# A fused decoder layer on one core: last square before the sines, two tables filled in another place, another load order in the head

### What does this kernel compute?

```python
mod = silu(c) @ w_ada + b_ada
shift, scale, gate = split(mod, 3)
h = rmsnorm(x, g_norm) * (1 + scale) + shift          # x: 512 x 1024
proj = h @ w_in                                        # 1024 x 4096
q, k, v, z_attn, b_g, c_g, h_c, z_conv = split(proj)
q, k = rope(q, positions), rope(k, positions)          # needs a sine and a cosine table
y_attn = rmsnorm(block_sparse_attention(q, k, v), g_attn_out) * silu(z_attn)
y_conv = rmsnorm(b_g * conv3(c_g * h_c), g_conv_out) * silu(z_conv)
x = x + gate * (concat(y_attn, y_conv) @ w_out)
return rmsnorm(x, g_final)
```

### What was edited?

Five things move, all before or within the first chunks. The last x tile is squared ahead of the two sines. Between the first two modulation sums VectorE waits for its own first sum. Both table transposes stand behind the third x tile, in the place of two `keep_warm` matmuls. The cosine table goes through bank 7 (`keep_warm` takes bank 6) and is copied behind `h_hi` of chunk 0, and chunk 0 takes its products in another order, with the waits for the tables at the products that overwrite those banks. Behind the last x transpose stand five `keep_warm` matmuls of 256 columns, with waits for the first and the second sum between them, where there was one. The load of the x columns, which waits for the last square, is issued behind the weights of the third chunk instead of ahead of them.

```diff
             for j in range(KT):
                 load_raw(j, whead_d[j], HEAD_W)
+                if j == 2:
+                    sp.wait_ge(x_sq, TT)
+                    sp.dma_start(xt[:, :, XW:], xcols_d).then_inc(xc_in, 16)
...
-                if j == 1:
-                    sp.wait_ge(x_sq, TT)
-                    sp.dma_start(xt[:, :, XW:], xcols_d).then_inc(xc_in, 16)
...
             square_x(2)
+            square_x(3)
             act.wait_ge(angle, angle_steps)
             for src, dst in ((ang, sin_k), (turns, cos_k)):
...
-            square_x(3)
...
-            act.wait_ge(trig_tr, 2)
-            nc.scalar.activation(cos_t[:, :], bank(3), ACT.Copy).then_inc(trig_ok, 1)
             act.wait_ge(x_rstd, TT)
             scale_last_x(0, P)
...
+                if j == 0:
+                    act.wait_ge(trig_tr, 2)
+                    nc.scalar.activation(cos_t[:, :], bank(7), ACT.Copy).then_inc(trig_ok, 1)
                 nc.scalar.activation(h32[:, j % 2], xs, ACT.Identity, scale=gs[:, j:j + 1],
...
-                elif j:
-                    dve.wait_ge(mod_step, 2 * j + two - 1)
+                elif j or two:
+                    dve.wait_ge(mod_step, 2 * j + two - (1 if j else 0))
...
-                nc.tensor.matmul(bank(7, 0, w), ident[:, :], mask[:, 0:w], start=True, stop=True)
+                nc.tensor.matmul(bank(6, 0, w), ident[:, :], mask[:, 0:w], start=True, stop=True)
...
-                b, src = ((2, sin_k), (3, cos_k))[n]
+                b, src = ((2, sin_k), (7, cos_k))[n]
...
                         if m < TT - 1:
-                            if m == 2:
-                                table(0)
-                                table(1)
                             pe.wait_ge(x_norm, m + 1)
                         else:
-                            keep_warm(2 * P)
-                            keep_warm(P)
+                            table(0)
+                            table(1)
...
-                    pe.wait_ge(trig_ok, 2)
                     pe.wait_ge(cb_ok, 2)
                     pe.wait_ge(hhi_half, 1)
-                    order = (2, 3, 4, 5, 6, 0, 1)
+                    order = (2, 3, 4, 5, 0, 1, 6)
...
-                    if j == 0 and n == 6:
+                    if j == 0 and n == 0:
                         pe.wait_ge(hw_hi0, 2)
-                    if j == 0 and n == 0:
                         pe.wait_ge(rows_ok, 1)
+                    if j == 0 and n in (1, 6):
+                        pe.wait_ge(trig_ok, 1 if n == 1 else 2)
...
             x_tile(0)
+            keep_warm(2 * P)
+            keep_warm(2 * P)
+            pe.wait_ge(mod_step, 1)
+            keep_warm(2 * P)
+            keep_warm(2 * P)
+            pe.wait_ge(mod_step, 2)
             keep_warm(2 * P)
             for j in range(KT):
                 head_chunk(j)
```

### Where does the old version spend its time?

How to read it: one execution, slowest core, us unless ns; L and a number is a source line. 1 busy time by engine, 2 the same in 40 slices (tenths; PEclk the granted TensorE clock), 3 DMA queues, 4 the chain that set the end, 5 groups by cost and what they waited for, 6 DMA issues and landing times.

```text
span 271.8 us, 3656 instructions
## 1 busy us (share of the span) xinstructions
PE 260.7 (96%) x1268; PEld 214.2 (79%) x1268; DVE 207.8 (76%) x333; ACT 136.9 (50%) x230; POOL 117.4 (43%) x71
## 2 busy tenths in 40 slices
PE   4899999999999999999999999999999999999991
PEld 1578888888888888888888888888888888888881
DVE  5788998699998976969969666924595568997454
ACT  5774566646096434491634623546836763102342
POOL 2610000467333433083366332347667966661340
PEclk9999999999999999999999999999999999999997
DMA  6999994598504642039563112632932782000034
GB/s 241 384 412 421 407 379 161 210 331 244 221 2 154 141 168 77 4 141 351 138 180 114 45 43 77 154 80 78 273 116 77 261 355 81 0 0 2 15 140 154
DMA packets 12740, 46.43 MB, mean 171 GB/s; under 512 B 1969, under 2 KB 2481, under 8 KB 11442
## 3 DMA queue, kind: packets, MB, share of 16 engines
q1 hardware_dynamic: 12432, 45.94, 48.9%
q10 hardware_dynamic: 290, 0.27, 0.3%
HBM read 39.90 MB, written 2.10 MB: 155 GB/s over the span
## 4 chain that ended last, share of the span: by engine, by line
PE 91%; DMA 2%; ACT 2%; issue 1%; POOL 1%; SPq 0%; DVE 0%; POOLq 0%; ACTq 0%
PE ps L1084 22%; PE ps L1086 22%; PE ps L1085 22%; PE ps L1169 5%; PE ps L1256 4%; PE ps L1246 3%; PE ps L1234 3%; PE ps L1184 2%; PE ps L1192 2%; DMA xt<-in_x 2%; PE ps L1182 2%; PE ps L1190 2%; ACT x_junk L327 1%; POOL rstd L617 1%; PE ps L1176 1%
## 5 line engine op out<-in xcount | busy, mean ns | idle before, releaser
L630 POOL TENSOR_TENSOR w_lo<-raw,w_hi 128x1024 fp32r<-128x1024 f32 x29 | 75.0, 2597 | 106.5 <-ACT w_hi L349 70.3
L1084 PE MATMUL ps<-h_lo,w_hi 128*128 128x512 f32 x200 | 79.2, 396 | 0.0
L1086 PE MATMUL ps<-h_hi,w_hi 128*128 128x512 f32 x200 | 78.0, 390 | 0.0
L1085 PE MATMUL ps<-h_hi,w_lo 128*128 128x512 f32 x200 | 78.0, 390 | 0.0
L1084 PEld LDWEIGHTS ps<-h_lo,w_hi 128*128 128x128 f32 x200 | 37.6, 188 | 8.0
L1086 PEld LDWEIGHTS ps<-h_hi,w_hi 128*128 128x128 f32 x200 | 37.5, 188 | 7.9
L1085 PEld LDWEIGHTS ps<-h_hi,w_lo 128*128 128x128 f32 x200 | 37.6, 188 | 7.4
L349 ACT ACTIVATE w_hi<-raw 128x1024 fp32r<-128x1024 f32 x29 | 30.3, 1050 | 4.0 <-DMA raw<-in_wslots 4.0
L439 ACT ACTIVATE probs<-probs,rmin 128x384 f32<-128x384 f32 (+3 forms) x32 | 17.5, 550 | 13.4 <-DVE rmin L880 13.3
L890 DVE TENSOR_SCALAR probs<-probs,prec 128x384 f32<-128x384 f32 (+3 forms) x32 | 20.7, 709 | 0.3
L880 DVE CUSTOM_DVE_ANT_0 probs<-mask,ps 128x384 f32<-128x384 f32 (+3 forms) x32 | 13.4, 483 | 4.8 <-PE ps L1234 4.8
(11 more groups left out here) (154 smaller groups left out, 495.6 us busy)
## 6 DMA issues: line engine op xcount, KB each, us to landing
raw<-in_wslots SPq DMA_DIRECT2D x33, 512.0 KB, 3.4
ada<-in_ada SPq DMA_DIRECT2D x10, 1024.0 KB, 11.0
raw<-in_whead SPq DMA_DIRECT2D x8, 448.0 KB, 10.1
xt<-in_x SPq DMA_DIRECT2D x4, 512.0 KB, 5.4
ada<-in_ada SPq DMA_DIRECT2D x4, 512.0 KB, 9.1
qd<-qt SPq DMA_DIRECT2D x16, 128.0 KB, 2.4
kd<-kt SPq DMA_DIRECT2D x16, 128.0 KB, 2.3
x<-in_x SPq DMA_DIRECT2D x4, 512.0 KB, 6.7
```

The lines of the kernel that those rows point to most:

```text
L630: nc.gpsimd.tensor_tensor(lo, src[:, :], hi.bitcast(F32), ALU.subtract).then_inc(s_lo, 1)
L1084: nc.tensor.matmul(o, a_hi, b_lo, start=start, stop=False)
L1085: nc.tensor.matmul(o, a_lo, b_hi, start=False, stop=False)
L1086: return nc.tensor.matmul(o, a_hi, b_hi, start=False, stop=stop)
```

### What were the times without the change?

| | before |
|---|---|
| time, median of 3 runs | 273.66 us (273.26 to 273.84) |
| the profiled execution | 273.56 us, its span 271.8 us |
| TensorE busy | 260.7 us (96% of the span) |
| chain of work that ended last | TensorE 91% |
| mean granted TensorE clock | 0.993 |
| DMA share, 9 to 40 us of the span | 0.97 to 1.04 of the 16 engines |
| a square of an x tile, a sine (ScalarE) | 1.06 us, 0.61 us |
| VectorE's first two sums start | 10.83 us, 12.10 us (the second ends at 13.39) |
| four sine-table transposes from 10.01 us | 1.12 us |

### What happened to the run time?

Run time stayed within half a per cent, up by 0.45%.

| | before | after |
|---|---|---|
| median of 22 runs each | 273.42 us (272.89 to 274.58) | 274.96 us (272.81 to 275.94) |
| ratio | | 1.0045, 95% interval 1.0031 to 1.0059 |
| profiled execution, its span | 273.56 us, 271.8 us | 275.94 us, 274.1 us |
| first product of chunk 0 starts | 15.46 us | 17.79 us |
| rest (time of the profiled execution less that start) | 258.10 us | 258.15 us |

The change makes the kernel 0.45% slower, about 1.2 to 1.5 us. Of the 2.38 us between the two traced executions, 2.33 lie before chunk 0, so neither the other load order nor the later cosine copy costs or brings anything behind its start. Both traces of the changed kernel are from the ends of its spread; by the same rest its median of 274.96 us would go with a start near 16.8 us (an estimate).

The account below looks back on a forecast made before the run. The start of chunk 0 was taken to bound the kernel: last transpose 13.7 + 0.12 + 2.15 us of padding = 15.95 us, 0.5 us later than before, giving 274.1 us, range 273.2 to 275.3.

Parts of the forecast that it names:

- no change: Whole kernel: time within 0.2% of the kernel before, chance 0.46, against 0.40 for slower and 0.14 for faster.
- the last gate of chunk 0: Before chunk 0: five keep_warm matmuls, not h_hi, set its start near 15.95 us, 0.5 us later than before.
- the end follows the start of chunk 0: From chunk 0 on: TensorE waits only 1.1 us for the last 1/rms and 0.4 us for h_hi, both before it.
- the load order is worth nothing: Loads: what the change does to them is worth nothing, as long as no later wait opens.
- The mis-sized term: Behind the last x transpose: about 0.43 us of issue per keep_warm, 2.15 us for five.
- would add more: Stretch before chunk 0: a slower TensorE would delay the start further; no size given.
- The moment of the last x transpose: Before chunk 0: out near 13.7 us instead of 14.35, 0.65 us gained.
- the forecast's limit: ScalarE before the last x transpose: sine about 1.2 us later, its transposes and 0.67 us copy ahead of the last scaling.
- The pause and the early square: Last 1/rms on GpSimd: power before the sums or in their pause may end near 12.5 us instead of 13.8.

### Why the kernel became slower, and where the forecast was too small

The forecast was 274.1 us (273.2 to 275.3), slightly slower, with no change as the likeliest of the three outcomes. Measured: 274.96 us for 273.42, ratio 1.0045. The single figure has the right sign and the range holds, but the figure is too small by a factor of about three (0.44 us forecast, 1.2 to 1.5 measured), and the outcome held likeliest, no change, did not come.

**The main cause: padding became the last gate of chunk 0.** The forecast said that five `keep_warm` matmuls behind the last x transpose (padding, whose result nobody reads), instead of one, and not `h_hi` (the operand that ScalarE makes for chunk 0), would set the start of chunk 0. That held. With four of the five and their waits taken out of the changed kernel, it took 273.22 us, ratio 0.9993 (0.9980 to 1.0005), so without them the whole loss is gone. The same four put into the kernel before cost 0.38% (0.26 to 0.50%), about 1.0 us, and moved the start of its chunk 0 from 15.46 to 16.41 us. In the slower of its two traced executions the changed kernel had `h_hi`'s first half ready at 15.47 us and started chunk 0 at 17.79. The two waits for sums between the five were over before the first of them began.

**That the end follows the start of chunk 0, and the load order is worth nothing: right.** Time less start was 258.10 us before and 258.15 and 258.16 us in the two traces after, and in all eight traced executions of this case it lies between 258.05 and 258.26. TensorE waits for nothing behind that start.

**The mis-sized term: the padding at the fast rate only.** The forecast took 0.43 us for one `keep_warm`, 2.15 for five, from the kernel before, where the engine had come to its fast rate by then, and named a slower TensorE as something that "would add more", without a price. On the chain five took 2.16 us when they were put into the kernel before, as forecast, but 3.35 us in the slower traced execution of the changed kernel. The reason lies ahead of them. The table transposes now stand behind the third x tile and no longer fill the time in which TensorE waits for it: it idles 1.5 us there (0.3 in the faster trace) where it had no wait before, and the forecast had no term for this wait. Then the four transposes of 1/rms take 1.06 us instead of 0.65, and most of the padding's time passes at half rate, with its records 0.43 us apart instead of 0.22 until 16.7 us; the granted clock of these stretches reads 1.00 all the same, so it does not show this. In the eight traces of this case the rate rose the later the longer TensorE had waited for the third tile: at 11.4 to 12.5 us with no wait (four traces), by 13.1 with 0.2 us, at 13.6 with 0.3, 14.5 with 1.0 and 17.1 with 1.5. With one 512-column matmul put into the idle stretch the five took 2.33 us by the timeline instead of 3.56, and the ratio fell from 1.0045 to 1.0016 (1.0002 to 1.0030): some 0.8 us (0.0029 of 273.4, give or take 0.5 by the two intervals) of the loss hang on that idle stretch. It costs this much only with the padding behind it: with one `keep_warm` instead of five, filling the stretch changed the ratio from 0.9993 to 0.9983, within the intervals. The Trainium skill, "TensorE: Matmul & The Clock Gate", Part 1, has half rate as the default that activity lifts, at a point that varies from run to run; the traces agree that it varies: the padding took 2.39 us in one execution of the changed kernel (idle wait 0.3 us) and 3.56 in the other (1.5 us). As it varies by itself too, from 11.4 to 12.5 us with no wait, this pair alone would not show the wait as the cause; the run with the stretch filled does.

**The moment of the last x transpose.** Forecast at 13.7 us, limited by the sine and its 0.67 us copy on ScalarE. It came at 14.37 us in the slower trace and at 13.07 in the other. The limit was TensorE: from the third tile on it was busy without a gap, with twelve slow transposes in 2.64 us ahead of the last one in the slower trace. Of the 1.84 us by which chunk 0 started later there than the forecast 15.95, about 0.7 are this term and 1.2 the padding. With the idle stretch filled and one `keep_warm`, at the fast rate, the forecast's limit showed: TensorE waited 0.2 us for ScalarE, and the last transpose came at 13.85 us. The landing of the third tile has its part in the spread: its square began at 8.77 and at 7.38 us in the two executions of the changed kernel, with 275.94 and 273.48 us.

**The pause and the early square: the power came earlier; which of the two brought it is open.** The last power of 1/rms (on GpSimd, beside VectorE's two sums for chunk 0) was to end near 12.5 us instead of 13.8; it ended at 12.96 in the slower trace and 11.75 in the faster, each time 0.4 us behind the first sum instead of the second. Since it now also starts beside the first sum, the early square may have done this without the pause: in the kernel before, the tiny add that GpSimd began beside the first sum ended at 12.13 us, right behind that sum, with no pause there. Alone it takes 0.57 us, beside a sum 1.39 to 1.64. The Trainium skill, "SBUF — State Buffer", Who interferes with whom, has it that a VectorE instruction with two inputs in SBUF and a GpSimd one that reads SBUF shut each other out until the first is done; the traces agree, as each power that overlaps a sum ends 0.4 us behind that sum. Once the padding is out of the way the change brings a small gain: with the idle stretch filled and one `keep_warm` the kernel took 272.82 us, ratio 0.9983 (0.9973 to 0.9993), 0.5 us less than before, and its last x transpose came 0.50 us earlier than in the kernel before (13.85 for 14.35). That the earlier power is what brings it is likely and not shown alone.

**The account.** From the kernel before, step by step: the changed kernel with its idle stretch filled and one `keep_warm` −0.17%, four more `keep_warm` at the fast rate +0.33% (1.0016 less 0.9983), the stretch left idle and its slow rate +0.29%, together the 0.45% measured. The same four in the kernel before cost 0.38%, which agrees. A difference of two of these ratios is good to about ±0.2%.

**Left open.** The table transposes moved alone in the kernel before gave a median of 275.89 us, ratio 1.0082 (1.0053 to 1.0111), with runs from 272.74 to 276.41 us. Only the fastest was traced, and it shows no loss. That edit took out two `keep_warm` as well, as the change does. So these two together are harmful in most executions of the kernel before, by more than the whole change, while the changed kernel with one `keep_warm` has no loss. Which other part of the change makes up for it, and whether the rate stayed low into chunk 0 in the slow runs, stays open.

### What carries over to other kernels?

Price padding matmuls as work on the engine, from the rows of that engine, and ask what is ready when the last of them is done: where the data is there first, each is pure loss (here 0.43 us, at the slow rate 0.85). A `keep_warm` in an idle stretch is another matter: here one of 512 columns made the kernel faster. Ask of every instruction that is moved on TensorE what fills its old place: an idle wait early on can make what stands behind it slower. When a gain on a side engine (here 0.9 us on the last 1/rms) does not reach the end, look at what the bottleneck engine itself queues behind it.

### What did the runs show of the hardware?

- The rate at which TensorE works early in a kernel shows in the lengths of its instructions and not in the granted clock, which reads 1.00 from 12 to 14 us in the changed kernel, where four transposes take 1.06 us against 0.60 us from 21.16 us on (a stretch: its length, the busy time of TensorE, its weight loads, VectorE, ScalarE and GpSimd, then the granted clock, the DMA share, GB/s):

```profile
12.00:14.00 2.00, 2.00 (x11) 2.00 (x11) 1.83 (x4) 1.31 (x4) 1.21 (x2) 1.00 1.03 364
```

- Adding a matmul of 512 columns ahead of the tables made the kernel faster, by 0.29% with five `keep_warm` behind them; with one the 0.10% lie within the intervals.
- The third of the four x tiles landed over 1 us earlier in one execution of the changed kernel than in the other: its square, which waits for it, began at 7.38 and at 8.77 us. The changed kernel spreads by 3.1 us over 22 runs, the one before by 1.7. The chain of the kernel before runs through this load as well, so the landing alone does not explain the difference; the padding, 1.17 us longer in the slower execution, is another part of it.
